# Two blocks of differences in one GpSimd instruction, in a stick-breaking attention kernel

## What was changed

Off the diagonal, GpSimd no longer takes one difference of 128x512 for each unit, but one of 128x1024 for an even and an odd unit together, after the odd one's scan. The scan that writes a row anew waits for the instruction that read it, and that is now the odd unit's for both; the list scheduler gets the new operation with an estimate of 1.9 us. The diagonal blocks stay as they were. GpSimd's wait for the turned pair buffer is made once for a pair. Buffers stay as they were.

```diff
--- before.py
+++ after.py
@@ -216,6 +216,11 @@
     return (range(0, 4), range(4, 8))
 
 
+def share_of(units, u):
+
+    return u if units[u]["diag"] else u | 1
+
+
 def unit_of(x):
 
     if x[0] in ("q", "g"):
@@ -279,10 +284,13 @@
         op(("S", u), "PE", 0.25 * wide(x), ("remain", u - Z_RING) if u >= Z_RING else None,
            ("qcopy", b, hd) if x["first"] and ii == 0 else None, rank=-2000.0)
         op(("keep", u), "ACT", 0.15 + 0.44 * wide(x), ("S", u), rank=-50.0)
-        op(("remain", u), "DVE", scan(x), ("keep", u), ("share", u - 4) if u >= 4 else None, rank=0.8)
+        op(("remain", u), "DVE", scan(x), ("keep", u), ("share", share_of(units, u - 4)) if u >= 4 else None, rank=0.8)
         m = u // 2
-        op(("share", u), "POOL", 0.21 + 0.85 * wide(x), ("remain", u), ("one", b, hd) if x["diag"] else None,
-           ("turn", m - AA_PAIRS) if u % 2 == 0 and m >= AA_PAIRS else None, rank=0.0)
+        if x["diag"]:
+            op(("share", u), "POOL", 0.21 + 0.85 * wide(x), ("remain", u), ("one", b, hd),
+               ("turn", m - AA_PAIRS) if u % 2 == 0 and m >= AA_PAIRS else None, rank=0.0)
+        elif u % 2 == 1:
+            op(("share", u), "POOL", 1.9, ("remain", u), ("turn", m - AA_PAIRS) if m >= AA_PAIRS else None, rank=0.0)
         if u % 2 == 1:
             n = u // 4
             op(("turn", m), "SP", 1.25, ("share", u), ("V", n - AT_RING, 1) if n >= AT_RING else None, lag=TURNED)
@@ -356,7 +364,7 @@
         op(("bc", n), "PE", 2.1, ("diag", n), clear, rank=-900.0, bank="take")
 
     chains = [[("S", u) for u in range(n_u)], [("keep", u) for u in range(n_u)], [("remain", u) for u in range(n_u)],
-              [("share", u) for u in range(n_u)], [("turn", m) for m in range(n_u // 2)],
+              [("share", u) for u in range(n_u) if share_of(units, u) == u], [("turn", m) for m in range(n_u // 2)],
               [("V", n, h) for n in range(n_u // 4) for h in range(2)]]
     for k in ("q", "g", "qcopy", "gsig", "sg", "og", "out", "bh", "cast", "gate", "esig", "pin", "bmul", "hple"):
         chains.append(sorted(x for x in ops if x[0] == k and (k != "out" or x[1] < 7)))
@@ -1251,7 +1259,7 @@
             ii, c0 = x["ii"], x["c0"]
             dve.wait_ge(*at("sn_made", u))
             if u >= 4:
-                dve.wait_ge(*at("a_made", u - 4))
+                dve.wait_ge(*at("a_made", share_of(units, u - 4)))
             if x["first"]:
                 dve.tensor_tensor_scan(out=P3[:, ii, c0 + 1:513], data0=PS[u % Z_RING][:, c0:], data1=MASK[:, 0:512 - c0],
                                        initial=1.0, op0=ALU.mult, op1=ALU.max).then_inc(*done("p_made", u))
@@ -1443,17 +1451,21 @@
 
 
             x = units[u]
-            ii, c0 = x["ii"], x["c0"]
+            ii, c0, m = x["ii"], x["c0"], u // 2
             if x["diag"]:
                 pool.wait_ge(*at("one_made", x["b"], x["hd"]))
             pool.wait_ge(*at("p_made", u))
-            m = u // 2
-            if u % 2 == 0 and m >= AA_PAIRS:
+            if m >= AA_PAIRS and not (x["diag"] and u % 2 == 1):
                 pool.wait_ge(*at(at_sem(m - AA_PAIRS), (m - AA_PAIRS) // 2))
-            before, left = P3[:, ii, c0:512], P3[:, ii, c0 + 1:513]
+            if x["diag"]:
+                pool.tensor_tensor(out=AA[u % (2 * AA_PAIRS)][:, c0:], in0=P3[:, ii, c0:512], in1=P3[:, ii, c0 + 1:513],
+                                   op=ALU.subtract).then_inc(*done("a_made", u))
+                return
+            before, left = P3[:, ii - 1:ii + 1, 0:512], P3[:, ii - 1:ii + 1, 1:513]
             if x["back"]:
-                before, left = P3[:, ii, 1:513][:, ::-1], P3[:, ii, 0:512][:, ::-1]
-            pool.tensor_tensor(out=AA[u % (2 * AA_PAIRS)][:, c0:], in0=before, in1=left, op=ALU.subtract).then_inc(*done("a_made", u))
+                before, left = left[:, :, ::-1], before[:, :, ::-1]
+            pool.tensor_tensor(out=AA_PAIR[m % AA_PAIRS].rearrange("p (i s) -> p i s", i=2), in0=before, in1=left,
+                               op=ALU.subtract).then_inc(*done("a_made", u))
 
         def embed_add(b, d):
             hv = H4[:, group(b), d, :]
```

## The computation

```python
def stick_breaking(q, k, v):
    # A[t,s] = sigmoid(z_ts) * prod_{s<j<t} (1 - sigmoid(z_tj))
    ...
        z = jnp.einsum('bthd,bshd->bhts', qb, kb).astype(jnp.float32) * scale
        ...
        log_beta = jnp.where(causal, jax.nn.log_sigmoid(z), -jnp.inf)
        log_1m = jnp.where(causal, jax.nn.log_sigmoid(-z), 0.0)
        suffix = lax.cumsum(log_1m, axis=3, reverse=True) - log_1m
        a = jnp.exp(log_beta + suffix).astype(vb.dtype)
        outs.append(jnp.einsum('bhts,bshd->bthd', a, vb))
    ...

def reference(...):
    ...
            q, gate = jnp.split(hn @ b_w_in[j], 2, axis=-1)
            o = stick_breaking(q, k_sh, v_sh).reshape(B, S, B_WIDTH)
            mix = (o * jax.nn.silu(gate)) @ b_w_out[j]
        h = h + mix
        h = h + jax.nn.sigmoid(h @ ple_gate_w[i]) * (p[i] @ ple_w[i])
```

## Where the time went without the edit

| | |
|---|---|
| time, median of 3 runs | 2257.61 us (2257.12 to 2261.05) |
| the profiled execution's own span, slowest core | 2257.9 us (the 8 cores: 2251.3 to 2257.9 us) |
| TensorE matmul busy | 2030.6 us, 90% |
| VectorE busy | 1612.1 us, 71% |
| GpSimd busy | 964.0 us, 43% |
| ScalarE busy | 855.3 us, 38% |
| GpSimd differences (L1456), all 640 | 428.3 us + 148.1 us |

### One profiled run, no edit

One profiled execution on the slowest core, in us unless ns is written; L12 is line 12 of the kernel. 1 busy time (PEld: TensorE's weight loads), 2 busy tenths in 40 slices (PEclk: granted clock), 3 DMA queues, 4 the chain that ended last, 5 costly groups with the idle time before them and its releaser, 6 DMA issues.

```text
span 2257.9 us, 36527 instructions; the slowest of 8 cores (2251.3 to 2257.9 us)
## 1 busy us (share of the span) xinstructions
PE 2030.6 (90%) x9460; PEld 911.2 (40%) x9460; DVE 1612.1 (71%) x2238; ACT 855.3 (38%) x1583; POOL 964.0 (43%) x1150
## 2 busy tenths in 40 slices
PE   5999999999999999999999767888897887889896
PEld 2444444444444444444444222333343333334343
DVE  4777355764477644784554899999866999999865
ACT  3442033320333113331132444555544555555442
POOL 1231012310032100320110778897856788798851
PEclk9999999999999999999999888999999898999998
DMA  6787444765457644675434556798866777778874
GB/s 135 156 131 113 64 77 89 126 103 72 92 95 111 106 67 83 102 122 92 74 68 80 122 117 127 149 175 151 169 144 135 141 157 140 161 167 188 165 202 140
DMA packets 359477, 277.00 MB, mean 123 GB/s; under 512 B 306160, under 2 KB 308464, under 8 KB 358128
## 3 DMA queue, kind: packets, MB, share of 16 engines
q1 hardware_dynamic: 328960, 162.78, 33.6%
q0 software_dynamic: 30320, 111.88, 30.8%
HBM read 304.67 MB, written 29.36 MB: 148 GB/s over the span
## 4 chain that ended last, share of the span: by engine, by line
PE 61%; DVE 16%; issue 9%; POOL 6%; DMA 3%; ACT 3%; SPq 1%; DVEq 1%; POOLq 0%; ACTq 0%
PE ps L699 10%; PE ps L757 9%; PE ps L734 8%; PE ps L740 7%; PE ps L862 5%; PE ps L770 5%; DVE BP L1259 3%; POOL HTO L1456 3%; PE ps L877 3%; PE ps L826 2%; DVE BP L1263 2%; PE ps L793 2%; DVE BP L1256 2%; PE ps L844 2%; PE ps L891 2%
## 5 line engine op out<-in xcount | busy, mean ns | idle before, releaser
L1456 POOL TENSOR_TENSOR HTO<-BP 128x512 bf16<-128x512 f32 (+1 forms) x480 | 428.3, 907 | 179.6 <-DVE BP L1256 109.8
L1028 ACT ACTIVATE ps<-ps 128x512 f32<-128x512 f32 (+3 forms) x640 | 318.6, 519 | 325.1 <-PE ps L826 322.2
L1344 POOL DMA_DIRECT2D RING<-wts x176 | 96.2, 548 | 795.6 <-PE ps L757 210.8
L1259 DVE TENSOR_TENSOR_SCAN BP<-ps,BP,CST 128x512 f32<-128x512 f32 x256 | 315.4, 1270 | 14.4 <-ACT ps L1028 9.0
L826 PE MATMUL ps<-XK,MISC 128*128 128x512 bf16 (+3 forms) x640 | 214.9, 370 | 120.2 <-DVE BP L1259 60.7
L862 PE MATMUL ps<-HTA,RING 128*128 128x512 bf16 x1024 | 271.0, 402 | 12.3 <-DVE HTA L1091 9.3
L757 PE MATMUL ps<-XK,RING 128*128 128x512 bf16 x1024 | 226.4, 383 | 11.2 <-DVE XK L1197 11.2
L1256 DVE TENSOR_TENSOR_SCAN BP<-ps,CST 128x512 f32<-128x512 f32 (+3 forms) x256 | 196.8, 809 | 34.9 <-ACT ps L1028 34.1
L1372 POOL TENSOR_TENSOR SQQ<-SQQ 128x512 f32<-128x512 f32 x126 | 161.6, 1283 | 108.3 <-ACT SQQ L957 107.4
L844 PE MATMUL ps<-AT_ALL,GV 128*128 128x512 bf16 (+3 forms) x640 | 167.0, 378 | 29.7 <-DMA AT_ALL<-HTO 14.2
L826 PEld LDWEIGHTS ps<-XK,MISC 128*128 128x128 bf16 x640 | 65.0, 102 | 258.9 <-issue 220.4
(11 more groups left out here) (115 smaller groups left out, 3192.9 us busy)
## 6 DMA issues: line engine op xcount, KB each, us to landing
RING<-wts POOLq DMA_DIRECT2D x144, 512.0 KB, 5.8
RING<-wb SPq DMA_DIRECT2D x96, 512.0 KB, 4.5
wb<-wts POOLq DMA_DIRECT2D x40, 512.0 KB, 7.9
RING<-wb SPq DMA_DIRECT2D x61, 320.0 KB, 4.0
RING<-wts POOLq DMA_DIRECT2D x32, 320.0 KB, 4.2
y<-H SPq DMA_DIRECT2D x32, 256.0 KB, 2.9
AT_ALL<-HTO SPq DMA_TRANSPOSE x288, 3.2
H<-x SPq DMA_DIRECT2D x8, 512.0 KB, 16.0
```

Source lines behind the costliest of these rows:

```text
L1028: act.activation(out=z, in_=z, func=AF.Sigmoid, scale=-float(SCALE)).then_inc(*done("sn_made", u))
L1259: dve.tensor_tensor_scan(out=P3[:, ii, 0:512][:, ::-1], data0=PS[u % Z_RING][:, :], data1=MASK, initial=P3[:, ii, 512:513], op0=ALU.mult, ...
L1456: pool.tensor_tensor(out=AA[u % (2 * AA_PAIRS)][:, c0:], in0=before, in1=left, op=ALU.subtract).then_inc(*done("a_made", u))
```

## Forecast, written ahead of the run

The prediction took VectorE to set the pace in the off-diagonal attention. From 2257.6 us it added 22 us of scan stalls less 12 us hidden, about 10 us, giving 2268 us, range 2250 to 2292.

## On the chip

Run time went up by 0.52%.

The changed kernel takes 2271.88 us (median of 5 runs), before it was 2257.61 us; the ratio is 1.0052, with a 95% interval of 1.0036 to 1.0068. It is slower by about 12 us. The 2257.61 us and all ratios, here and in the experiments, are taken over runs in which no die was slowed (one of the five after was, and the other four have a median of 2270.4 us), of both kernels on the same chip. A ratio is always against the kernel before.

The account below looks back on a forecast made before the run.

Parts of the forecast that it names:

- VectorE sets the pace, so the time GpSimd gets back is worth little: Off-diagonal attention: VectorE busy 86.75 of 90 us; GpSimd gets back 36 us, little of it on the path.
- The even scan's slack shrinks to two scans, and the pair fits when GpSimd is free: Off-diagonal scans: the even scan waits for the pair, 1.9 us and hand-overs within 2.54 us, about 0.4 us left.
- 22 us lost, 12 of them hidden, 10 us net: First two query groups: 64 additions at 0.35 us lose 22 us; existing VectorE idle time and list order hide 12.
- The list, computed anew, helps: Scheduler's order, recomputed with the longer instruction: with existing VectorE idle time, part of the 12 us taken off the loss.
- No scan waits, 2248 us: Additions fall in GpSimd's gaps, 36 us freed let embedding additions and norms end earlier; 2248 us, faster given 0.22.

## Review

### Why the time rose, and what of the prediction held

**The main cause.** GpSimd's difference of 128x1024 at the end of a head makes VectorE wait at the beginning of the next one. In the old order of instructions, 48 of these, one at the end of each head that has blocks off the diagonal, with every other pair left as two instructions, gave a ratio of 1.0051 (1.0035 to 1.0068) to the kernel before; the complete change gave 1.0052. 96 joint instructions everywhere but in the last block of a head gave 1.0013. The scans' idle time that GpSimd ended (mean of the 8 cores) was 7.2 us before, 17.8 us with the 48, 18.3 us with the change, 8.6 us with the 96: it moves with the time. The place counts, though: with all 192 pairs joint in the old order it was 22.4 us at the same 1.0051, and of the 4.6 us more, 3.8 lie inside the heads. TensorE's granted clock is not the cause. It averaged 0.960 in the runs with the 48 and 0.961 in those of the kernel before on the same chip. The complete change, in its new order, shows 0.954; what that lower clock costs was not isolated.

**How it works.** A scan writes the row that the scan four units before it wrote, and must wait until its difference is taken. Inside a head, two full scans (2 x 1.27 = 2.54 us) cover the pair instruction of 1.90 us and its hand-overs, just as worked out. At a head's end the scans that follow are the diagonal ones, of 512, 384, 256 and 128 columns. The first two take 2.04 us in the trace instead of 2.5, so the third waits for the pair, 0.24 us at one border of the trace, at 1357.12 us. And all four take 2.94 us, while GpSimd, after the pair, must still set the start columns and take the first diagonal difference before the first full scan may write: 0.53 us more. From the first diagonal scan to the first full one that border took 3.82 us, against 2.91 us in the kernel before. A single difference of 1.04 us begins at the same point and ends 0.85 us earlier, and in the kernel before no scan waited at this border.

**"VectorE sets the pace, so the time GpSimd gets back is worth little": held.** The joint instruction took 1895 ns (1.9 us forecast), 192 x (2 x 1043 - 1895) ns = 37 us less in the differences and 31 us less in GpSimd's whole busy time, and the kernel got slower. The fixed cost per instruction is thus 191 ns. The Trainium skill's page "GPSIMD Engine Reference", section 3.1, names two software dispatch hops in the cost of a GpSimd instruction; this trace shows the amount, not the hops.

**"The even scan's slack shrinks to two scans, and the pair fits when GpSimd is free": held inside a head, and was taken for the only case.** The scans' waits for GpSimd inside the heads are 1.5 us a core of 18.3. The step that failed is the next one: that the stalls come inside the heads of the first two query groups, where an addition stands ahead of a pair, 64 times 0.35 us = 22 us. That place shows almost nothing; the borders of heads, which the sum left out, show 16.8 us a core, against 7.0 before. The row of the diagonal differences (407 ns for 128 columns) was read for the slope of GpSimd's cost, and never for what it also says: that the scans beside them are short too, and the cover with them. Additions do play a part, but at the borders: in 6.9 of the 16.8 us a core that lie there (before: 4.2 of 7.0), one was among the two GpSimd instructions just before the one that was waited for.

**22 us lost, 12 of them hidden, 10 us net: right in size by luck.** The forecast of 2268 us stood against 2271.88 us, and the range of 2250 to 2292 held it. But inside the heads the waits rose by 1.3 us a core (0.2 to 1.5) and not by 22, so there was no such loss of which 12 us could be hidden, and the rise of 9.8 us at the borders (7.0 to 16.8) was put at nothing. The errors cancelled.

**"The list, computed anew, helps": did not hold.** It was counted among what softens the loss. The new order with single differences everywhere took 1.0025 (1.0014 to 1.0035) against the kernel before, so it costs 0.25% on its own, and the joint instruction about 0.27% on top of it; in the old order the joint instruction costs 0.51%. The new order does lower the waits for GpSimd, from 22.4 to 18.3 us a core, and loses as much elsewhere. Where it loses was not isolated.

**"No scan waits, 2248 us", the strongest way to the other side: did not come.** Scans waited more, not less, and no run was faster for the time freed on GpSimd: with the 96 pairs joint outside the last blocks, which frees about 18 us (96 x 0.19), the ratio was 1.0013.

The Trainium skill's page "Perfetto Trace Analysis", section Optimization Strategy, tells the reader to find the gaps between an engine's slices and what blocks it there. That is what found the place here: the group's 16.9 us of idle time ahead of the backward scans named a difference of the diagonal block, an instruction that the change had left alone.

### What to carry to other kernels

Joining two instructions that read a ring of buffers frees the first half's buffer later; hold that against the work that covers it at every place of the loop, and first at the seams, where the covering instructions are the short ones. Slack worked out from the steady state (two scans of 2.54 us here) says nothing of a head's edge (two of 2.04 us). If the joint form is wanted, leave the last block of each head in two instructions: with the other 96 pairs joint the kernel took 1.0013 times as long as before, so even then it would need another use for GpSimd's free time to gain anything; no run here shows such a use.

### What the runs showed of the hardware that was not expected

At the one border compared here, a stall of VectorE cost a little more than the idle time recorded. In the kernel before, a scan that follows another without a wait starts about 0.09 us before the record of the one ahead ends (1355.50 against 1351.96 + 3.63 = 1355.59 us). A wait forfeits that: the border at 1357 us lost 0.91 us where 0.24 + 0.53 = 0.77 us of idle time are recorded.

GpSimd's subtraction from float32 to bfloat16 took 1.66 ns a column, as (1895 - 1043) / 512 and as (1043 - 407) / 384, while its addition with float32 output took 1.27 us for 512 columns. If both have the same fixed 0.19 us, that is 2.1 ns a column. The Trainium skill's page "GPSIMD Engine Reference", section 3.1, gives about 2.6 cycles for an element of a float32 addition, at 1.2 GHz some 2.2 ns by its figures. The additions agree with it; for the subtraction the measured 1.66 ns holds. Whether its narrower output, the operation or its two inputs from one row make the difference is open.
